# Softmax denominators from a sum of two exponential tiles, and a bias added by VectorE, in a hybrid attention and gating layer

## The edit

The four denominator matmuls of a block become two: VectorE first adds the two masked exponential tiles (key block before, own key block) into a new tile US. The bias of the gate's value path, so far a matmul with one row of ones, is added by VectorE from a tile that holds it on every partition; GELU on ScalarE then reads that tile instead of PSUM. The bias now comes as a 128x512 load in the SyncE queue. The tile bsB goes: its data is loaded into Cmat. The planner gets new values of t.

```diff
         def vs_post(tt, b):
             vb = tt % 2
-            S.op("act", lambda e: e.activation(out=vs_f[:, vb, :], in_=pbank[b.i][:], func=AF.Gelu),
-                 reads=[b], writes=[("vs_f", vb)], t=600, table="gelu")
+            S.op("dve", lambda e: e.tensor_tensor(out=vs_f[:, vb, :], in0=pbank[b.i][:], in1=bvs_bc[:], op=ALU.add),
+                 reads=[b, "c_bvs"], writes=[("vs_f", vb)], t=690)
+            S.op("act", lambda e: e.activation(out=vs_f[:, vb, :], in_=vs_f[:, vb, :], func=AF.Gelu),
+                 reads=[("vs_f", vb)], writes=[("vs_f", vb)], t=600, table="gelu")
...
             def mmvs(e):
+                ins = None
                 for k in range(8):
-                    e.matmul(pbank[b.i][:], lhsT=xT[:, k, tt * 128:(tt + 1) * 128], rhs=w_in[:, k, OFF_VS:OFF_VS + 512],
-                             start=(k == 0), stop=False)
-                return e.matmul(pbank[b.i][:], lhsT=ones_row[0:1, :], rhs=bvs_row[0:1, :], start=False, stop=True)
-            S.op("pe", mmvs, reads=[("xT", tt), "ones_row", "bvs_row"] + [("w", 10 + i) for i in range(4)], writes=[b], t=2150)
+                    ins = e.matmul(pbank[b.i][:], lhsT=xT[:, k, tt * 128:(tt + 1) * 128], rhs=w_in[:, k, OFF_VS:OFF_VS + 512],
+                                   start=(k == 0), stop=(k == 7))
+                return ins
+            S.op("pe", mmvs, reads=[("xT", tt)] + [("w", 10 + i) for i in range(4)], writes=[b], t=1730)
...
+            if n:
+                S.op("dve", lambda e: e.tensor_tensor(out=US[:, pp], in0=PT[:, pp, 0], in1=PT[:, pp, 1], op=ALU.add),
+                     reads=[("PT", pp, kb, g) for kb in kbs for g in range(2)], writes=[("US", pp)], t=750)
+            den = US[:, pp] if n else PT[:, pp, 1]
...
                 for g in range(2):
-                    for i, kb in enumerate(kbs):
-                        ins = e.matmul(pbank[bd_.i][g * 64:(g + 1) * 64, :], lhsT=ones64[:, :], rhs=PT[:, pp, kb, g, :],
-                                       start=(i == 0), stop=(i == len(kbs) - 1))
-                return ins
...
+                    ins = e.matmul(pbank[bd_.i][g * 64:(g + 1) * 64, :], lhsT=ones64[:, :], rhs=den[:, g, :], start=True, stop=True)
+                return ins
...
-                 writes=[bn_, bd_], t=1080)
+                 writes=[bn_, bd_], t=860)
...
-        S.op("dve", lambda e: e.tensor_copy(out=bvs_row[:], in_=bvs_f[:]), reads=["c_bvs"], writes=["bvs_row"], t=410)
...
-                for key, dst, src, nb in (("c_sink", esink_col[:], sink_d, 20000), ("c_mask", mask[:], mask_d, 131072)):
+                for key, dst, src, nb in (("c_bvs", bvs_bc[:], bvs_d, 262144), ("c_sink", esink_col[:], sink_d, 20000),
+                                          ("c_mask", mask[:], mask_d, 131072)):
```

More of the change, by code:

```diff
@@ L231, in build_program @@
     bv_d = din("bv_bc", [128, 128])
-    bvs_d = din("bvs_row", [1, 512])
+    bvs_d = din("bvs_bc", [128, 512])
     sink_d = din("sinks", [128, 4])
@@ L277, in build_program @@
         ones64 = sb("ones64", [128, 64], BF16)
-        ones_row = sb("ones_row", [1, 128], BF16)
         esink_col = sb("esink_col", [128, 4], F32)
@@ L282, in build_program @@
         bv_bc = sb("bv_bc_sb", [128, 128], F32)
-        bvs_f = sb("bvs_f", [1, 512], F32)
-        bvs_row = sb("bvs_row_sb", [1, 512], BF16)
+        bvs_bc = sb("bvs_bc_sb", [128, 512], F32)
+        US = sb("US", [128, 2, 2, 512], BF16)
         WT = sb("WT_bf", [128, 8, 128], BF16)
         tril = sb("tril_sb", [128, 128], F32)
-        bsB = sb("bsB_sb", [128, 4, 128], F32)
         lnb = sb("lnb_sb", [128, 4], F32)
@@ L511, in vs_by_group @@
             banks = [Bank() for _ in range(4)]
[L513 to L516, removed]
-                return ins
-            S.op("pe", mmb, reads=["ones_row", "bvs_row"], writes=banks, t=1000)
             for cg in range(4):
@@ L525, in mm @@
                             ins = e.matmul(pbank[banks[tt].i][:, cg * 128:(cg + 1) * 128], lhsT=xT[:, k, tt * 128:(tt + 1) * 128],
-                                           rhs=w_in[:, k, c0:c0 + 128], start=False, stop=(cg == 3 and k == 7))
+                                           rhs=w_in[:, k, c0:c0 + 128], start=(k == 0), stop=(k == 7))
                     return ins
@@ L565, in values @@
             kbs = [1] if n == 0 else [0, 1]
+            if n:
+                S.op("dve", lambda e: e.tensor_tensor(out=US[:, pp], in0=PT[:, pp, 0], in1=PT[:, pp, 1], op=ALU.add),
+                     reads=[("PT", pp, kb, g) for kb in kbs for g in range(2)], writes=[("US", pp)], t=750)
+            den = US[:, pp] if n else PT[:, pp, 1]
+            dkeys = [("US", pp)] if n else [("PT", pp, 1, g) for g in range(2)]
             bn_, bd_ = Bank(), Bank()
@@ L574, in mmpv @@
                 for g in range(2):
-                    for i, kb in enumerate(kbs):
-                        ins = e.matmul(pbank[bd_.i][g * 64:(g + 1) * 64, :], lhsT=ones64[:, :], rhs=PT[:, pp, kb, g, :],
-                                       start=(i == 0), stop=(i == len(kbs) - 1))
-                return ins
-            S.op("pe", mmpv, reads=[("PT", pp, kb, g) for kb in kbs for g in range(2)] + [("v", (n - 1 + kb) % 8) for kb in kbs] + ["ones64"],
-                 writes=[bn_, bd_], t=1080)
+                    ins = e.matmul(pbank[bd_.i][g * 64:(g + 1) * 64, :], lhsT=ones64[:, :], rhs=den[:, g, :], start=True, stop=True)
+                return ins
+            S.op("pe", mmpv, reads=dkeys + [("PT", pp, kb, g) for kb in kbs for g in range(2)] + [("v", (n - 1 + kb) % 8) for kb in kbs] + ["ones64"],
+                 writes=[bn_, bd_], t=860)
             lb = j % 2
@@ L678, in constants_of_mixing @@
                 S.op("dve", lambda e, jj=jj: e.scalar_tensor_tensor(out=Cmat[:, jj, :], in0=pbank[cb.i][:, jj * 128:(jj + 1) * 128],
-                                                                    scalar=lnb[:, jj:jj + 1], in1=bsB[:, jj, :], op0=ALU.mult, op1=ALU.add),
-                     reads=[cb, "c_lnb", "c_bsB"], writes=[("Cmat", jj)], t=340)
+                                                                    scalar=lnb[:, jj:jj + 1], in1=Cmat[:, jj, :], op0=ALU.mult, op1=ALU.add),
+                     reads=[cb, "c_lnb", ("Cmat", jj)], writes=[("Cmat", jj)], t=340)
         memset(nh[:], -0.5, "nh")
@@ L685, in build_program @@
         memset(ones64[:], 1.0, "ones64")
-        memset(ones_row[:], 1.0, "ones_row")
         for n in range(4):
             queue(load_x(n))
-        for key, dst, src in (("c_gcol", gcol[:], gcol_d), ("c_ident", ident[:], ident_d), ("c_biasfm", bias_fm[:], biasfm_d),
-                              ("c_bv", bv_bc[:], bv_d), ("c_bvs", bvs_f[:], bvs_d)):
+        for key, dst, src in (("c_gcol", gcol[:], gcol_d), ("c_ident", ident[:], ident_d), ("c_biasfm", bias_fm[:], biasfm_d), ("c_bv", bv_bc[:], bv_d)):
             load("act", key, dst, src, 30000)
@@ L711, in build_program @@
                 for key, dst, src, nb in (("c_tril", tril[:], tril_d, 65536), ("c_lnb", lnb[:], lnb_d, 20000),
-                                          ("c_lng", lng[:], lng_d, 20000), ("c_bsB", bsB[:], bsB_d, 262144)):
+                                          ("c_lng", lng[:], lng_d, 20000), ([("Cmat", jj) for jj in range(4)], Cmat[:], bsB_d, 262144)):
                     queue(load("sp", key, dst, src, nb))
@@ L838, in _host_layout @@
         "bv_bc": np.ascontiguousarray(np.broadcast_to(b_in_p[OFF_V:OFF_V + 128], (128, 128))),
-        "bvs_row": np.ascontiguousarray(b_in_p[OFF_VS:OFF_VS + 512].reshape(1, 512)),
+        "bvs_bc": np.ascontiguousarray(np.broadcast_to(b_in_p[OFF_VS:OFF_VS + 512], (128, 512))),
         "sinks": np.ascontiguousarray(np.repeat(np.asarray(inp["attn_sinks"])[0].reshape(2, 1, 4), 64, axis=1).reshape(128, 4)),
```

## The program it belongs to

```python
h = rmsnorm(x, norm_g)
proj = h @ w_in + b_in                               # (B, S, 2816)
q, k, v, z_a, u_s, v_s, z_s = split(proj)
# attention: blocks of 128 queries see their own and the previous block of keys, window 128
p = exp(scores - m)                                  # 8 query heads, 2 key/value heads
probs = p / (sum(p, -1) + exp(sink - m))
attn = (probs @ v) * silu(z_a)
# spatial gate: chunks of 128 positions, causal 128x128 matrix per channel group
u_s, v_s = gelu(u_s), gelu(v_s)
sgu = u_s * (tril(w_s) @ layernorm(v_s) + b_s) * silu(z_s)
out = rmsnorm(x + concat(attn, sgu) @ w_out + b_out, final_norm_g)
```

## The kernel as it stood

| what | value |
|---|---|
| time, median of 2 runs | 601.05 us (598.66 to 603.43) |
| the profiled execution's own time | 599.12 us |
| its span, slowest core | 597.5 us (cores 592.6 to 597.5) |
| mean granted TensorE clock, both dies | 0.962 |
| TensorE busy | 529.5 us (89%) |
| VectorE busy | 361.3 us (60%) |
| ScalarE busy | 341.3 us (57%) |
| GpSimd busy | 277.0 us (46%) |
| chain that ended last | PE 69%, DVE 10%, issue 9%, ACT 7% |

### Profiler output for the unedited kernel

One profiled execution on the slowest core, in us unless ns is written; L12 is line 12 of the kernel. 1 busy time (PEld: TensorE's weight loads), 2 busy tenths in 40 slices (PEclk: granted clock), 3 DMA queues, 4 the chain that ended last, 5 costly groups with the idle time before them and its releaser, 6 DMA issues.

```text
span 597.5 us, 9767 instructions; the slowest of 8 cores (592.6 to 597.5 us)
## 1 busy us (share of the span) xinstructions
PE 529.5 (89%) x3138; PEld 241.1 (40%) x3138; DVE 361.3 (60%) x520; ACT 341.3 (57%) x649; POOL 277.0 (46%) x307
## 2 busy tenths in 40 slices
PE   1798569998799989999899989999799989999684
PEld 1364224444244443444344443544344443444131
DVE  1656996464655684648755684647655684656254
ACT  4456634439366853675566853675555864634841
POOL 2334966428631772338331772348341672313330
PEclk9999988999799999999999999999899999999687
DMA  7999540231014000340025000440014100020002
GB/s 227 337 327 302 85 65 2 87 123 75 2 71 177 35 1 1 138 146 1 1 72 177 35 1 1 142 142 1 1 64 171 48 2 1 37 106 1 1 36 106
DMA packets 15461, 49.97 MB, mean 84 GB/s; under 512 B 2481, under 2 KB 2865, under 8 KB 15410
## 3 DMA queue, kind: packets, MB, share of 16 engines
q1 hardware_dynamic: 13680, 47.13, 22.6%
q0 software_dynamic: 1152, 2.10, 2.3%
q10 hardware_dynamic: 578, 0.11, 0.1%
HBM read 34.66 MB, written 16.78 MB: 86 GB/s over the span
## 4 chain that ended last, share of the span: by engine, by line
PE 69%; DVE 10%; issue 9%; ACT 7%; POOL 2%; DMA 2%; ACTq 0%; DVEq 0%; POOLq 0%
PE pb L443 31%; PE pb L636 19%; PE pb L504 5%; DVE mixT L623 3%; PE pb L571 3%; PE pb L477 3%; DVE xT L431 2%; PE pb L576 2%; ACT junk L389 2%; PE pb L542 2%; DMA bvs_f<-bvs_row 2%; DVE vln L495 2%; ACT xn_bf L406 2%; DVE PT L559 1%; POOL gate L614 1%
## 5 line engine op out<-in xcount | busy, mean ns | idle before, releaser
L443 PE MATMUL pb<-xT,w_in_bf 128*128 128x512 bf16 x1088 | 258.4, 393 | 13.0 <-DVE xT L431 6.5
L443 PEld LDWEIGHTS pb<-xT,w_in_bf 128*128 128x128 bf16 x1088 | 105.5, 101 | 154.4 <-issue 45.1
L636 PE MATMUL pb<-w_out_bf,mixT 128*128 128x512 bf16 x512 | 119.4, 389 | 2.3 <-DVE mixT L596 2.3
L550 ACT ACTIVATE PT<-pb 128x512 bf16<-128x512 f32 x126 | 65.4, 600 | 42.1 <-PE pb L542 42.1
L413 POOL TENSOR_TENSOR x_t<-x_t,bout_sb 128x1024 f32<-128x1024 f32 x32 | 78.3, 2458 | 0.1
L636 PEld LDWEIGHTS pb<-w_out_bf,mixT 128*128 128x128 bf16 x512 | 50.5, 100 | 65.6 <-issue 9.8
L586 ACT ACTIVATE LR<-pb,esink_col 128x128 f32<-128x128 f32 x128 | 36.9, 384 | 65.5 <-PE pb L576 65.5
L592 POOL TENSOR_TENSOR LR<-LR,zaT 128x512 f32<-128x512 f32 x32 | 38.8, 1211 | 74.1 <-ACT LR L590 74.1
L655 POOL TENSOR_TENSOR st_fr<-st_fm,neghalf 128x1 f32<-128x1 f32 x32 | 17.6, 549 | 108.3 <-DVE st_fm L652 108.3
L555 POOL TENSOR_SCALAR_AFFINE_SELECT PT<-PT 128x512 bf16<-128x512 bf16 x62 | 42.7, 711 | 50.0 <-ACT PT L550 50.0
L650 ACT ACTIVATE junk<-y_t 128x1024 bf16<-128x1024 f32 x32 | 33.9, 1061 | 54.7 <-DVE y_t L644 54.7
(11 more groups left out here) (69 smaller groups left out, 560.4 us busy)
## 6 DMA issues: line engine op xcount, KB each, us to landing
x_t<-x SPq DMA_DIRECT2D x32, 512.0 KB, 3.8
out<-y_t SPq DMA_DIRECT2D x32, 512.0 KB, 2.6
x_t<-w_in SPq DMA_DIRECT2D x4, 512.0 KB, 12.7
y_t<-w_in SPq DMA_DIRECT2D x4, 512.0 KB, 13.4
sgt<-w_in SPq DMA_DIRECT2D x4, 512.0 KB, 17.0
mixT<-w_in SPq DMA_DIRECT2D x4, 512.0 KB, 16.4
w_out_bf<-w_out POOLq DMA_DIRECT2D x8, 256.0 KB, 10.3
PT<-w_in SPq DMA_DIRECT2D x2, 512.0 KB, 17.6
```

The lines of the kernel that those rows point to most:

```text
L443: ins = e.matmul(pbank[b.i][:], lhsT=w_in[:, k, col:col + 128], rhs=xT[:, k, :], start=(k == 0), stop=(k == 7))
L550: S.op("act", lambda e, b=b, pt=pt: e.activation(out=pt, in_=pbank[b.i][:], func=AF.Exp, scale=0.125), reads=[b], writes=[("PT", pp, kb, g ...
L636: ins = e.matmul(pbank[banks[hf].i][:], lhsT=mixT[:, ec, tt * 128:(tt + 1) * 128], rhs=w_out[:, ec, hf * 512:(hf + 1) * 512], start=(ec == ...
```

## On the chip

Change in run time: +3.0%.

The changed kernel takes 619.87 us, median of 11 runs; the kernel before took 602.69 us beside it, median of 10. The ratio is 1.0302, 95% interval 1.0279 to 1.0325: slower by 3%. The profiled execution took 620.61 us with a span of 619.1 us. TensorE's mean granted clock fell from about 0.96 to about 0.92 on every core.

What follows compares the result with a forecast made beforehand. TensorE was taken to set the pace in steady stages. Denominators -6.7, start -2 and VectorE's longer chain +4.8 made about -4 us, taken to -5 for a chance of freed copies: 596 us, range 586 to 606.

Steps and rivals of the forecast that it cites:

- the bias matmuls, 11.8 us of TensorE time: Gate's value path: removing 28 matmuls of 0.42 us saves 11.8 us, which becomes idle time before the transposes.
- idle gaps: VectorE's queue: gaps like one of 1.45 us take in most of the 2.7 us of four added passes per stage.
- the longer wait as no loss beyond the time not won: Stretch before the transposes: an earlier TensorE only waits longer for VectorE's copies of xT, so 11.8 us become idle.
- 0.7 us per stage for later copies: VectorE's queue: one added pass per stage probably lengthens the chain, seven times 0.7 us, a loss of 4.8 us.
- the denominator saving: Denominator matmuls on TensorE: half of 0.43 us over 31 blocks, 6.7 us, outside the stretch before the transposes, counts.
- the 2 us counted for the bias row at the start: Start of kernel: VectorE no longer idles 2.07 us for the bias row; 2 us counted as gain.
- The prediction's own worst case: Seven stages: all four new passes delay the copies, 19 us more against 9 gained, near 611 us; slower by over 2%: 0.09.

## Afterwards

### Why the kernel became slower, and where the prediction failed

The main cause is that the bias of the gate's value path moved from TensorE to VectorE. In each steady stage TensorE has one long wait, for VectorE's copies of the transposed input xT. The move lengthened it at both ends, and TensorE's clock fell behind the longer wait. Without the bias matmuls TensorE finished its work ahead of the wait 24.43 us after the first value-path matmul of the stage instead of 26.15; the copies came 28.57 us after it instead of 27.07. The wait grew from 2.35 to 5.56 us. Behind it the granted clock stood at 0.50 (1.2 GHz) for most of the next 6 us, and sixteen matmuls took 4.78 us instead of 3.63.

A steady stage grew by 2.47 us, from 67.62 to 70.09. With 22 matmuls, whose result is overwritten, put into the wait, and everything else in place, the copies came no earlier, but a stage took 68.10 us and the kernel 613.5 us: 1.99 us of each stage are the clock. As an estimate, 1.99 us of clock and 1.50 us of later copies, less 0.86 us for the denominators (half of 0.43 us in four blocks), make 2.63 us, close to the 2.47. With the bias half alone the kernel took 615.0 us (slower by 1.6 to 3.0%) and a stage 70.12 us; with the denominators alone it took 585.3 us, against about 602.6 us before the change.

The copies are late because VectorE's four mixT products ahead of them (the mixed values times GpSimd's gate) last longer, 7.45 us instead of 5.97; they begin 21.20 us after the first value-path matmul, before 21.18. GpSimd works beside them, and where it was idle, in the last stage of the kernel before, the four took 2.48 us. The change moved more of GpSimd's work there from two sides. The addition stands ahead of GELU, the switch to the SiLU table, zsT (the SiLU that goes into the gate) and GpSimd's gate; the gate and GpSimd's additions to x behind it came 0.81 us later; and the scores, 1.72 us earlier on a TensorE without bias matmuls, brought GpSimd's masks beside the last two products. With the addition cut to one column, and the same order, the products took 6.52 us, the copies came 0.93 us earlier, a stage took 68.36 us instead of 70.09, and the kernel 610.9 us instead of 619.9. That GpSimd holds the products up is read from the traces; no run took its work away.

Point by point:

- Right: the prediction said that the bias matmuls, 11.8 us of TensorE time, lie in a stretch where TensorE only waits longer if it is earlier. The wait for xT grew from 2.35 to 5.56 us, and 16 matmuls per stage whose result is overwritten, put into it (some 20 us in all), left the kernel at 620.7 us. It also said that idle gaps take in most of the four additions on VectorE's queue; that queue did reach the mixT products on time.
- Failed: it took the longer wait as no loss beyond the time not won. It left out TensorE's clock, which cost 1.99 us of each stage. This and the 1.73 us that a stage gained from shorter additions overlap, since a shorter wait also spares clock.
- Mis-sized: it allowed 0.7 us per stage for later copies, over seven stages, 4.8 us in all, as one more addition on VectorE's queue. The copies moved by 1.50 us, and what moved them was not that queue but GpSimd's work beside the mixT products.
- Left out: the planner's answer in the last stage. It put the last GELU behind the SiLU work, and mixing behind that, 27.3 us after the first value-path matmul instead of 15.6; from the eighth stage to the end it is 74.07 us instead of 67.13. With the whole change in the order of before, this part took 66.12 us, so its 6.9 us are the order's. The late mixing is the smaller part of them: with the bias half alone it is as late, and this part took 68.59 us. The rest goes with TensorE's waits ahead of the output projections, 9.4 us with the whole change and 2.3 us with the bias half alone. The run in the order of before had steady stages of 69.93 us, so there the order is not the cause.
- Failed: "the denominator saving lies outside that stretch and counts", 6.7 us. Alone, the denominators brought 2.6%, more than that. Beside the bias half they brought nothing: a steady stage is 70.09 us with them and 70.12 without. The copies came 28.57 us after the first value-path matmul with them and 27.50 without, which ate the saving. In the changed kernel a pass of VectorE for the output stands between the first two additions, with the bias half alone ahead of both, and the second addition starts 4.98 us after the first value-path matmul instead of 3.73; that this is what delays the gate is argued from the timelines and not tried.
- Failed: the 2 us counted for the bias row at the start. The first projection did begin at 19.61 us instead of 20.35, but the third stage begins 2.3 us later than before. What the first two stages lost was not taken apart.

The prediction was 596 us, and 619.9 us was measured. The step that failed is the price of the longer wait: nothing for the wait itself and 0.7 us per stage for later copies, where the clock took 1.99 us and the copies moved by 1.50. The prediction's own worst case, all four passes delaying the copies, gave 611 us and was still too low, because it held neither the clock nor the last stage.

### What to carry to other kernels

Before work moves from a busy engine to an idle one, follow the chain that releases the busy engine's next wait, through all engines that it passes, and look at what the others do beside it. If the work moved stands on that chain, or only lets the busy engine come to its wait earlier, the busy share of the engine that it leaves says nothing, and the new wait may be paid again in TensorE's clock: here 3.2 us more of wait cost 2 us of clock. A change of two halves should be timed as two: here one half was worth -2.6% and the other +2.3%, and together they cost 3.0%. Where a planner orders the work, look at the last stage by itself: here its new order cost 6.9 us.

### What the runs showed of the hardware that was not expected

- TensorE's clock can be kept up with work that is thrown away: 22 matmuls in each wait brought the kernel from 619.9 to 613.5 us, while 16, which left 2.13 us of wait, left the kernel at 620.7 us and shortened a steady stage only from 70.09 to 69.51 us.
- The copies of xT followed the start of GpSimd's gate by 11.4 to 12.1 us in every kernel measured here, though VectorE's mixT products ahead of them do not wait for the gate: in the changed kernel they start 0.25 us after its end, in the kernel before 0.86 us. In that stretch VectorE's four mixT products took 7.45 us in the changed kernel, while GpSimd was busy nearly throughout; the shortest single one took 0.675 us in the same trace and the longest 2.833 us. The Trainium skill ("SBUF — State Buffer", section "SBUF: two separate sides") says that VectorE instructions with two SBUF inputs and GpSimd instructions that read SBUF take turns at a shared port pair, held for a whole instruction. The trace agrees with this, in these durations, but no run here took GpSimd's work away.
- Each table load took 1.28 us on ScalarE, and the changed kernel has 28 of them where the kernel before has 27. The Trainium skill ("ScalarE: Activation LUTs", section "What ACT_TABLE_LOAD costs") says that a load takes about 1283 ns whatever the set of functions. The trace agrees, with a mean of 1283 ns; the one load more is that of the late GELU in the last stage.
